# A hybrid decoder layer with its first stages reordered: u by blocks of x, then v, mixing and gates, with the S5 work between them

**Profiler page.** How to read it: one execution, slowest core, us unless ns; L and a number is a source line. 1 busy time by engine, 2 the same in 40 slices (tenths; PEclk the granted TensorE clock), 3 DMA queues, 4 the chain that set the end, 5 groups by cost and what they waited for, 6 DMA issues and landing times.

```text
span 1014.9 us, 18002 instructions; the slowest of 8 cores (1011.2 to 1014.9 us)
## 1 busy us (share of the span) xinstructions
PE 941.7 (93%) x5810; PEld 485.6 (48%) x5810; DVE 659.5 (65%) x1080; ACT 319.1 (31%) x480; POOL 113.8 (11%) x192
## 2 busy tenths in 40 slices
PE   2699778899899999899999999999999999999996
PEld 0355435465455445644444444444444444775444
DVE  8886957771655656555873585754677874764577
ACT  4465575564522212333000243001331001443100
POOL 2023720000100020000200020200100200100003
PEclk9999799999999999899999999999999999999998
DMA  9939984115898996376253477233584243476202
GB/s 143 169 56 114 119 102 71 40 27 105 142 124 132 202 104 84 84 258 204 99 169 123 115 225 252 65 103 110 145 278 145 84 125 94 146 238 210 104 1 86
DMA packets 56304, 131.87 MB, mean 130 GB/s; under 512 B 7187, under 2 KB 14611, under 8 KB 54486
## 3 DMA queue, kind: packets, MB, share of 16 engines
q1 hardware_dynamic: 47910, 93.81, 29.0%
q0 software_dynamic: 8304, 36.91, 28.0%
HBM read 156.74 MB, written 27.64 MB: 182 GB/s over the span
## 4 chain that ended last, share of the span: by engine, by line
PE 79%; DVE 9%; DMA 4%; issue 4%; ACT 2%; POOL 1%; DVEq 0%; POOLq 0%; SPq 0%; ACTq 0%
PE psa L1592 54%; PE psb L1592 24%; DMA xJ<-xT 3%; DVE strm L630 1%; DVE k L621 1%; DVE lst L646 1%; PE psa L1952 1%; DVE merged L630 1%; DMA ring<-sc_w_up 1%; DVE psa L630 1%; DVE strm L621 1%; ACT CAp L1345 1%; ACT LTp L1345 1%; PE psb L1627 1%; DVE yT L630 1%
## 5 line engine op out<-in xcount | busy, mean ns | idle before, releaser
L1592 PE MATMUL psa<-x1T,ring 128*128 128x512 bf16 (+1 forms) x1280 | 228.1, 339 | 2.0 <-DMA ring<-sc_w_up 0.7
L1592 PE MATMUL psb<-ring,hid 128*128 128x512 bf16 x896 | 201.8, 379 | 0.0
L1592 PEld LDWEIGHTS psa<-x1T,ring 128*128 128x128 bf16 x1280 | 121.8, 98 | 107.9 <-issue 7.8
L621 DVE TENSOR_TENSOR hid<-rl 128x512 bf16<-128x512 f32 (+1 forms) x160 | 93.8, 586 | 82.5 <-ACT rl L1348 79.7
L1348 ACT ACTIVATE rl<-psa,cst 128x512 f32<-128x512 f32 (+1 forms) x160 | 96.8, 605 | 137.2 <-PE psa L1592 116.7
L1592 PEld LDWEIGHTS psb<-ring,hid 128*128 128x128 bf16 x896 | 86.5, 98 | 104.1 <-issue 2.8
L1348 ACT ACTIVATE pgt<-pgt 128x512 f32<-128x512 f32 (+1 forms) x34 | 21.4, 630 | 269.1 <-DVE pgt L621 269.1
L1348 ACT ACTIVATE sig<-psa,bhalf 128x512 f32<-128x512 f32 (+1 forms) x100 | 60.4, 606 | 131.0 <-PE psa L1592 117.0
L1592 PE MATMUL psa<-xJ,Wgb 128*128 128x512 bf16 (+1 forms) x320 | 63.9, 344 | 3.4 <-DVE vb L621 3.4
L1592 PE MATMUL psa<-xJ,Wga 128*128 128x512 bf16 (+1 forms) x320 | 62.4, 338 | 2.0 <-DVE yT L630 2.0
L1592 PE MATMUL psa<-Wpg,x1T 128*128 128x512 bf16 (+1 forms) x272 | 62.5, 379 | 0.0
(11 more groups left out here) (212 smaller groups left out, 1173.8 us busy)
## 6 DMA issues: line engine op xcount, KB each, us to landing
ring<-sc_w_up SPq DMA_DIRECT2D x128, 256.0 KB, 4.5
ring<-sc_w_down SPq DMA_DIRECT2D x112, 256.0 KB, 3.9
sc_w_up<-w_up POOLq DMA_DIRECT2D x8, 1024.0 KB, 20.8
sc_w_down<-w_down POOLq DMA_DIRECT2D x16, 512.0 KB, 19.5
strm<-x_tok SPq DMA_DIRECT2D x16, 512.0 KB, 7.3
o_y<-strm SPq DMA_DIRECT2D x15, 512.0 KB, 5.4
wlast<-sc_w_down SPq DMA_DIRECT2D x16, 256.0 KB, 5.7
xJ<-xT POOLq DMA_DIRECT2D x3, 1024.0 KB, 19.6
```

What stands on the lines that cost most here:

```text
L621: did(v.tensor_tensor(out=out, in0=a, in1=b, op=op).then_inc(dve_done, 1))
L1592: return t.matmul(out, lhsT=lhsT, rhs=rhs, start=start, stop=stop, **kw)
```

**Old kernel.**

| | us |
|---|---|
| time, median of 3 runs | 1017.24 |
| lowest and highest | 1016.51, 1043.76 |
| the profiled execution | 1016.48 |
| its span on the slowest core | 1014.9 |
| TensorE matmuls busy | 941.7 (93%) |
| VectorE busy | 659.5 (65%) |
| ScalarE busy | 319.1 (31%) |
| GpSimd busy | 113.8 (11%) |

**Reference program.**

```python
z = x @ w_in + b_in
u_a, z_b, gate_a, gate_b = split(z)
y_a, hT_re, hT_im = s5_mixer(u_a, ...)       # 32 groups of 16 channels, complex state of 64, scan over positions,
                                             # y = Re(C h) + D u, gelu, y * sigmoid(y @ w_glu + b_glu)
u_b, v_b = split(gelu(z_b))
v_b = layer_norm(v_b, sgu_ln_g, sgu_ln_b)
y_b = u_b * spatial_mix(v_b, sgu_w, sgu_b)   # tril(W_s[h]) @ v within chunks of 128 positions, 4 heads
merged = sigmoid(gate_a) * (y_a @ w_branch_a) + sigmoid(gate_b) * (y_b @ w_branch_b)
x1 = layer_norm(ALPHA * x + merged @ w_out + b_out)
ff = square(relu(x1 @ w_up + b_up)) @ w_down + b_down
ple = sigmoid(x1 @ w_ple_gate + b_ple_gate) * (p @ w_ple)
x2 = layer_norm(ALPHA * x1 + ff + ple)
```

**Modification.**

- The loads of x are issued as block 0, w_u, blocks 1 and 2, and, once block 0 is there, block 3; w_v follows w_u. After each block of x TensorE does the two `ub` units and four `u` units of that block (`S_UNITS`), now as plain 128x512 tiles.
- These tiles have the channels in another place than the S5 units want them. ScalarE writes them to `uX`, and 64 DMAs of 32 rows each move them to `uS` (`u_rows`). `uX` lies where `vb` will be written.
- Then come the 17 tiles of v with turns and chunks 0 to 6 between them, then u_b of heads 2 and 3 with the mixing of all four heads, then S5 units 0 to 3, then the twenty gate units with turns and chunks 8 to 15 and units 4 to 11; y of units 12 to 15 comes after the last gate.
- VectorE's S5 steps are dealt out by the columns that they take and no longer by their number.
- The sum of the two parts of C has its own place (`Csum`; it was written over `Bsum`).
- The casts of w_up: three between the tiles of v, the rest each after the one before has ended.

```diff
-BANK_T = [7, 4] * 4 + [7, 4, 5, 6] * 2
-
-TURN_AT = {0: [0], 1: [1], 2: [2], 3: [3], 7: [4], 8: [5], 9: [6], 10: [7], 15: [8], 16: [9], 17: [10], 18: [11]}
-CHUNK_AT = {1: [0], 2: [1], 3: [2], 4: [3], 9: [4], 10: [5], 11: [6], 12: [7], 16: [8], 17: [9], 18: [10], 19: [11]}
-WIDEN_AT = {3: (1, 0), 4: (1, 1), 13: (2, 0), 14: (2, 1)}
-
-G_WITHIN = {1: [6, 7], 5: [8, 9, 10, 11], 10: [12, 13, 14, 15]}
-G_Y = {2: [4, 5], 3: [6, 7], 7: [8, 9], 8: [10, 11], 11: [12, 13], 12: [14, 15]}
-G_SAMPLE = {3: 1, 8: 2, 13: 3}
-G_WIDEN = {3: 2, 8: 3}
+S_UNITS = [x for b in range(4) for x in [("ub", h, u) for u in ((b,) if b < 3 else (3, 4)) for h in range(2)] + [("u", qt, b) for qt in range(4)]]
+
+TURN_AT = {1: [0], 2: [1], 4: [2], 5: [3], 10: [4], 12: [5], 14: [6], 16: [7]}
+CHUNK_AT = {3: [0], 4: [1], 5: [2], 6: [3], 12: [4], 14: [5], 16: [6]}
+G_CHUNK = {5: [8], 6: [9], 7: [10, 11], 13: [12], 14: [13], 15: [14, 15]}
+G_TURN = {2: [8], 3: [9], 5: [10], 6: [11], 11: [12], 12: [13], 13: [14], 14: [15]}
+G_WITHIN = {5: [4, 5], 6: [6, 7], 13: [8, 9], 14: [10, 11], 18: [12, 13, 14, 15]}
+G_Y = {8: [4, 5], 9: [6, 7], 15: [8, 9, 10, 11]}
+G_SAMPLE = {9: 1, 15: 2}
+G_WIDEN_B = {0: (2, 0), 1: (2, 1), 9: (3, 0), 10: (3, 1)}
+G_WIDEN_C = {4: 1, 12: 2, 17: 3}
+
+USE4 = [("LTo", q) for q in range(8)] + [("ub", 2, 1), ("ub", 2, 3), ("ub", 3, 0), ("ub", 3, 2), ("ub", 3, 4), ("T", 1), ("T", 3), ("Y", 1), ("Y", 3), ("LTo", 8), ("LTo", 9),
+        ("LTo", 10), ("T", 5), ("LTo", 11), ("T", 7), ("Y", 5), ("Y", 7), ("LTo", 12), ("LTo", 13), ("LTo", 14), ("T", 9), ("LTo", 15),
+        ("T", 11), ("Y", 9), ("Y", 11), ("T", 13), ("T", 15), ("Y", 13), ("Y", 15)]
+USE7 = [("us",), ("ub", 2, 0), ("ub", 2, 2), ("ub", 2, 4), ("ub", 3, 1), ("ub", 3, 3)] + [x for qt in range(4) for x in (("T", 4 * qt), ("T", 4 * qt + 2), ("Y", 4 * qt), ("Y", 4 * qt + 2), ("Ys", qt))]
...
+            def u_rows(qt, b):
+                sp.wait_ge(act_done, at("act", "u", qt, b))
+                for q4 in range(4):
+                    sp.dma_start(out=uS[32 * b:32 * b + 32, 4 * qt + q4, 0:512], in_=uX[4 * qt + b][32 * q4:32 * q4 + 32, :]).then_inc(ld_u[qt], 16)
...
-            for bi, (t0, n) in enumerate(BLOCKS):
+            def load_xT(bi):
+                t0, n = BLOCKS[bi]
                 load(xJ[:, :, t0:t0 + n], "xT", t0, ld_x[bi])
+            load_xT(0)
+            load(Wu, "w_in", 0, ld_wu)
+            load_xT(1)
+            load_xT(2)
             pool(g.memset(ones, 1.0).then_inc(pool_done, 1))
             pool(g.memset(mhalf, -0.5).then_inc(pool_done, 1))
             pool.mark("ones")
-
+            g.wait_ge(ld_x[0], 16)
+            load_xT(3)
+            g.wait_ge(ld_wu, 16)
+            load(Wv, "w_in", 1024, ld_wv)
             g.wait_ge(ld_x[1], 16)
-            load(Wu, "w_in", 0, ld_wu)
-            g.wait_ge(ld_x[2], 16)
-            load(Wv, "w_in", 1024, ld_wv)
-            g.wait_ge(ld_wu, 16)
-            g.wait_ge(ld_wv, 16)
+            load(Wub[:, 1], "w_in", 768, ld_wub2)
+            g.dma_start(out=h0b.rearrange("p a b c -> p (a b c)"), in_=dr["h0"]).then_inc(ld_h0b, 16)
+            g.wait_ge(pe_done, at("pe", "us"))
+            g.wait_ge(pe_done, at("pe", "u", 3, 3))
+            load(Wgb[0], "w_in", 2560, ld_wgb[0])
 
...
-                if n < 12 and n % 3 < 2:
-                    cast("w_up", 2 * (n // 3) + n % 3, 2 * (n // 3) + n % 3 + 1, cast_up)
-                elif n == 2:
-                    load(Wub[:, 1], "w_in", 768, ld_wub2)
-                    g.dma_start(out=h0b.rearrange("p a b c -> p (a b c)"), in_=dr["h0"]).then_inc(ld_h0b, 16)
+                if n in (1, 6, 11):
+                    cast("w_up", n // 5, n // 5 + 1, cast_up)
             g.wait_ge(pe_done, at("pe", "v", 16))
             load(Wpb, "w_pb", 0, ld_wpb)
-            g.wait_ge(pe_done, at("pe", "us"))
-            g.wait_ge(pe_done, at("pe", "u", 15))
-            load(Wgb[0], "w_in", 2560, ld_wgb[0])
+            for i in range(3, 8):
+                g.wait_ge(cast_up, 16 * i)
+                cast("w_up", i, i + 1, cast_up)
             g.wait_ge(pe_done, at("pe", "G", 15))
             load(Wglu, "w_glu", 0, ld_wglu)
             g.wait_ge(act_done, at("act", "CAx", 3))
             load(Wpa, "w_pa", 0, ld_wpa)
             g.wait_ge(pe_done, at("pe", "Ys", 3))
+            g.wait_ge(ld_y[3], 256)
             load(Wga[0], "w_in", 1536, ld_wga[0])
...
-            s5 = itertools.chain(make_LT(0), v_bias(), make_LT(1), consts(), make_W(), scan(0), make_LT(2), sums(), scan(1), make_LT(3), make_CA(0))
-            s5b = itertools.chain(scan(2), make_CA(1), make_CA(2), scan(3), make_CA(3))
-
-            def tick(steps, k):
+            s5 = itertools.chain(make_LT(0), v_bias(), make_LT(1), consts(), make_W())
+            s5b = itertools.chain(sums(), scan(0), make_CA(0), make_LT(2))
+            s5c = itertools.chain(make_CA(1), scan(1), make_LT(3), make_CA(2))
+            s5_more = {8: scan(2), 13: make_CA(3), 16: scan(3)}
+
+            credit = [0]
+
+            def tick(steps, columns):
 
                 now[0] = "main"
-                for _ in itertools.islice(steps, k):
-                    pass
+                credit[0] += columns
+                while credit[0] > 0:
+                    n_ = next(steps, None)
+                    if n_ is None:
+                        credit[0] = 0
+                        break
+                    credit[0] -= n_
                 now[0] = "side"
...
+            now[0] = "main"
+            for _ in itertools.islice(s5, 5 + 2 + 5 + 1 + 20):
+                pass
+            now[0] = "side"
+            s5b = itertools.chain(s5, s5b)
             for n in range(17):
                 v_stats(n)
-                tick(s5, 2 if n < 14 else 0)
+                tick(s5b, 750)
                 v_aggr(n)
-                tick(s5, 2 if n < 10 else 0)
+                tick(s5b, 750)
                 if n == 11:
                     mix_sample(0)
-            tick(s5, 100)
-            tick(s5b, 3)
-            mix(0, 0)
-            mix(0, 1)
-            tick(s5b, 3)
-            mix(1, 0)
-            mix(1, 1)
             join()
-            tick(s5b, 8)
+            tick(s5b, 2048)
+            for h in range(2):
+                mix(h, 0)
+                mix(h, 1)
+            v_sample()
+            join()
+            tick(s5b, 1024)
             mix(2, 0)
             mix(2, 1)
-            join()
-            v_sample()
-            tick(s5b, 6)
+            tick(s5b, 1024)
             mix(3, 0)
             mix_sample(2)
             mix(3, 1)
             join()
+            s5c = itertools.chain(s5b, s5c)
             i = 0
             for m in range(NEARLY):
                 for u, (t0, n) in enumerate(UNITS):
                     v.wait_ge(act_done, at("act", "gate", i))
                     v.wait_ge(pe_done, at("pe", "b", m, u))
-                    if i == 15:
-                        v.wait_ge(act_done, at("act", "CAx", 3))
+                    if i == 14:
+                        v.wait_ge(act_done, at("act", "LTx", 3))
+                    elif i == 15:
+                        v.wait_ge(pe_done, at("pe", "TR", 15))
                     stt(mgB[m][:, t0:t0 + n], sig[i % 4][:, 0:n], 1.0, PS[2 + i % 2][:, 0:n], ALU.add, ALU.mult)
                     dve.mark("gated", i)
-                    if i == 0:
-                        tick(s5b, 2)
-                    tick(s5b, 4 if i else 2)
+                    if i in s5_more:
+                        s5c = itertools.chain(s5c, s5_more[i])
+                    tick(s5c, 3000 if u < 3 else 2000)
                     i += 1
+            tick(s5c, 100000)
...
+            def u_out(qt, b, bank):
+                s.wait_ge(pe_done, at("pe", "u", qt, b))
+                func(uX[4 * qt + b].rearrange("p (j n m) -> p j n m", j=4, n=16), PS[bank].rearrange("p (j m n) -> p j n m", j=4, m=8),
+                     AF.Identity, bias=c_["b_in"][:, qt:qt + 1])
+                act.mark("u", qt, b)
...
+            for i, (kind, a, b) in enumerate(S_UNITS):
+                (u_gate if kind == "ub" else u_out)(a, b, i % 4)
+                if i == 4:
+                    s.wait_ge(dve_done, at("dve", "Bbar"))
                     s.wait_ge(act_done, at("act", "zero"))
-                    widen_B(0)
...
+            def freed(uses, *key):
+                t.wait_ge(act_done, at("act", *uses[uses.index(key) - 1]))
...
-            def u_in(q):
+            def u_in(qt, b, bank):
                 for k in range(8):
-                    for jj in range(4):
-                        i = mm(PS[q % 2][32 * jj:32 * jj + 32, :], Wu[:, k, 32 * q:32 * q + 32], xJ[:, k, 512 * jj:512 * jj + 512],
-                               k == 0, k == 7, (0, 32 * jj))
-                done(i, "u", q)
+                    i = mm(PS[bank], Wu[:, k, 128 * qt:128 * qt + 128], xJ[:, k, 512 * b:512 * b + 512], k == 0, k == 7)
+                done(i, "u", qt, b)
...
```

(166 more changed lines are left out.)

241 lines of the change are left out of this document (75 added, 166 removed).

**Effect.** Run time went up by 0.76%.

| | before | after |
|---|---|---|
| time, median | 1016.88 us | 1024.49 us (1023.59 to 1025.22) |
| ratio after to before | | 1.0076, 95% interval 1.0056 to 1.0096 |
| the profiled execution, span of the slowest core | 1014.9 us | 1022.4 us |

In some executions of any kernel the cores of one die take longer at a lower granted clock; the ratios, and the times given with the experiments, leave these out, the medians of this table do not (before, one of four took 1043.76 us). The changed kernel is slower by 7.6 us. It is not slower where the change begins. The next table gives, as the median of the eight cores, when each stage was reached; the stages are the same in both kernels, only the S5 work between them differs.

The account below looks back on a forecast made before the run. TensorE was taken to set the pace in the first part, with holes; 1017.2 - 8 (waits) - 15 (idle time) + 8 (end of the gates) gave about 1002 us, range 987 to 1016.

Parts of the forecast that it names:

- What the load order and the w_u blocks give: Start to 200 us: TensorE loses about 8 us of waits and 15 us of idle time.
- The first term: First part of the program: TensorE's waits for x (3.3 us) and behind the LTp copies (4.5) go, about 8 us.
- The w_u matmuls: First part, on TensorE: four narrow matmuls side by side become one wide one, at the same cost.
- The second term: Between 100 and 200 us: 15 of TensorE's 22.1 idle us go, as VectorE's S5 work is spread out.
- held up in ScalarE's queue: Mixing: its first half holds up the next gate units in ScalarE's queue; a reason for 15 of 22.1 us, unpriced.
- VectorE's sum of work: Between 100 and 200 us: VectorE still does the same work, a reason why only 15 of 22.1 idle us go.
- the forecast's strongest way to the other side: VectorE falls behind in v and gates: the 15 us don't appear, the end costs 16, about 1025 us; no separate chance.
- The tail: End of the gates: last scans, then four y blocks, evictions and moves with nothing beside them before the GLU; costs 8 us.
- That a gain passes through the rest: After the tail: matmuls run back to back and pass the whole earlier gain through; no size of its own.

**Why the prediction was wrong: the cost at the end of the gates was put at 8 us and is three times that.**

**The outcome and its cause.** The changed kernel took 1024.5 us against 1016.9, and 1002 had been forecast. The main cause is that the last group of y now ends behind all twenty gates: its 16 moves of 32 rows, issued one after another from one queue at about 0.6 us each, run with nothing beside them, and the GLU starts 11.8 us after the last y. With four moves in place of the sixteen (the same bytes, rows in wrong places) the kernel took 1018.3 us, 6.2 of the 7.6 us less; the kernel before with the same edit took 1016.8 us as without it, nothing less, since there the moves ran beside seven gates. Against the forecast about 4 us are missing in the early part, 16 more were lost between the first gate and the GLU than the 8 that were counted, and 2 to 3 behind it.

**What the load order and the w_u blocks give: nearly right.** The forecast had the waits for x and LTp in the first 50 us go, about 8 us, and another 15 of the idle time between 100 and 200 us, 23 in all. The first term held: on the slowest core TensorE waits for x only ahead of its first matmul, and the 4.5 us behind LTp are gone. The w_u matmuls kept TensorE busy for 31.3 us before and for 29.2 as wide ones, so that they cost about the same, as forecast. The second term came out in the v stage alone. TensorE's idle time fell there from 20.8 to 3.7 us, and it was at the full clock from its first matmul to the end of v (granted 1.00, before 0.93). In the mixing stage it did not fall, 11.6 us before and 13.8 after: TensorE waits 6.0 us because the next gate units of u_b are held up in ScalarE's queue until heads 0 and 1 are mixed, which had been named but not priced, and 4.5 us for the last `LT` copy. Together that is 14.9 us less idle time and not 23. The first gate came 26.4 us sooner on the slowest cores. About 7.3 us of that are not won but moved: eight turns and eight chunks, about 0.46 us each, now stand among the gates. The other 19 us are the 14.9, 0.5 us of an earlier first matmul and about 4 us of matmul time that shrank, which the forecast did not have.

**VectorE's sum of work: named, but only half used.** The forecast said that VectorE still does the same work, and let only the stages ahead of the gates feel it. From the first gate to the GLU VectorE's busy time went from 37.4 us in 74.7 to 69.8 in 106.3. TensorE waits there for VectorE's `mgB` 5.7 us, for ScalarE's `CAp` copies 5.9 (1.0 before the change), and for the last states 1.2. With VectorE's tables of three of the four groups left out, 19.3 us of its work, the wait for `mgB` went to 0.2 us and the time fell by 4.1 us to 1020.4 (ratio 1.0028, 1.0014 to 1.0041); the wait for `CAp` stayed. That one is where the copies stand in ScalarE's list: one gate earlier it went to 0.2 us, but the time stayed at 1024.84 us, since TensorE then waited 4.0 us for the last states and did the last y at a granted clock of 0.60. A crowded VectorE had stood in the forecast's strongest way to the other side, with about 1025 us for it. Only half of that way came true: not the v stage falling behind, where the gain came, but the gates and the tail. That its figure lies so near the measured one is chance, as its terms were others (nothing of the 15 us won ahead of the gates and 16 lost at the end, where 11 of them were won and 24 lost). The stated range, up to 1016 us, left it out.

**The tail: the step that failed.** The forecast put 8 us on everything that comes back at the end of the gates. Between the first gate and the GLU 31.6 us came back on the slowest cores: 7.3 of moved work, 20.3 of idle time (9.5 of it after the last gate), and the rest, about 4, is busy time that has grown for the same matmuls, at a granted clock of 0.94 and 0.75 in the two parts of the stage where it had been 0.97 and 1.00. Without the moved work that is 24.3 us, three times the 8. For the moves the forecast went by a row in which evictions wait 7.0 us for them. That row tells what the moves of all four groups cost where they were hidden. What a group's moves take stood in SyncE's queue: 13.1 us for the last sixteen (four of them took 0.85 to 1.96 us there, why no run shows), 9.8 us in the changed kernel, where each took 0.51 to 0.58 us and the next was issued some 0.6 us after it. This time had to be added whole once no gate ran beside it. Shared between two queues the moves took 4.9 us, the stretch from the last y to the GLU fell from 11.8 to 7.1 us, and the time to 1021.6 us (ratio 1.0049, 1.0033 to 1.0065). The Trainium skill says this of such transfers (DMA: Bandwidth & Descriptors, Rules for kernel authors): under 64 KB mostly overhead is paid, and spreading them over the issuing engines only saves sequencer issue time. These moves are 32 KB each and landed 1.87 us after their issue, one of 128 KB 2.05 us, and what the second queue saved was issue time: both parts agree with the runs.

**That a gain passes through the rest: not wholly.** From the GLU's first matmul to the feed-forward part the kernel before took 168.3 us, the changed one 169.6, and the one with four moves 170.8 (medians of the cores' own lengths). About 1 us of each difference is the GLU itself, which follows the hole: on the slowest cores its granted clock was 0.84 in the changed kernel and 0.91 before. The Trainium skill (TensorE: Matmul & The Clock Gate, Part 1: The HAM clock gate) has the clock fall when TensorE is idle and return with work, and the rows show this after the hole: granted 0.50 in the first 4.3 us of the GLU and 0.94 in the other 15.5. The hole is not all of it, as before the change the first 4.5 us of the GLU had 0.62 too, behind a stage in which TensorE was busy for 15.5 of 17.3 us. The rest was not isolated; on the slowest core of the run with four moves one wait of 2.9 us stands behind VectorE's wait for x. The cores also drift apart, and the time is that of the slowest. As means of the runs, the median of the eight cores took 1013.5 us in the kernel before, 1020.4 in the changed one and 1013.5 with four moves; the slowest core took 1015.4, 1022.9 and 1016.7. So on the median core the four moves give back all that the change had cost, and what is left is the spread; what makes it was not taken apart.

**What the runs leave open.** With fewer moves and the tables left out together, the changed kernel took 1015.8 us (ratio 0.9987, 0.9975 to 1.0000): level with before, although the early part is 25 us ahead. The median of its cores took 1010.1 us against 1013.4, 3.3 less, and the slowest core 1014.2 against 1015.5. The other costs of the gate stage (the moved work, the S5 units' own waits, the clock) were read from the traces and not taken away one by one. Nor was SyncE's wait for the fourth y before the first move, at most 2.4 us of the tail, or the last y placed ahead of some of the gates. The single casts of w_up and the early load of w_u were not tried alone either; that the early part gains by them is argued from the traces, and no run isolates it.

**What to carry to other kernels.**

When work is moved later, look up what follows it and is hidden today: transfers whose issues take 13 us beside seven gate units, and cost nothing there, cost nearly their whole length once they stand last (9.8 us of issues, and the GLU 11.8 us after the last y). Price a stage that is being filled by the engine that will be short there, by the sum of its work, and not by the holes of the stage that is being emptied. And when one wait is cured and the time stays (here 5.9 us for a table copy became 2.8 and 2.1 us of other waits and a slower clock behind them), the chain behind it, here VectorE's list up to the last states, is what has to be shortened. Where the time is that of the slowest of eight cores, compare their median as well: it tells what a change gives, and the slowest core what the spread takes back.

**What the runs showed of the hardware that was not expected.**

Behind the last gate the issue of one move took 0.51 to 0.58 us of SyncE's queue, whatever its rows: in the changed kernel 16 moves of 32 rows took 9.78 us, and four moves of 128 rows with the same bytes in all took 2.46 us. The last of them landed 1.87 and 2.05 us after its issue began. In the kernel before, four of the sixteen issues took 0.85 to 1.96 us, and some moves landed 8 us and more after their issue. GpSimd issued its share at about the same pace, eight in 4.2 us.

A longer wait of TensorE cost more than its own length. The last four units of y took 4.3 us at a granted clock of 1.00 behind a wait of 1.2 us, and 6.7 us at 0.60, a mix of the two levels of 1.2 and 2.4 GHz, behind one of 4.0 us.
